# Cutting the width class of the fullest experts from 192 to 176 tokens in a routed decoder step

## The chip, the cores and the metric

The kernel runs on one core of one Trainium2 chip. The metric is the device time of one execution in microseconds (us); where several runs are shown, their median.

## The reference

The reference is one step of a small decoder for 288 tokens: 256 of a prompt and 32 of eight samples. Layer 0 has attention beside a delta-rule mixer and a dense SwiGLU. Layer 1 has a causal pooling mixer and then a mixture of eight experts, of which every token takes two. Only that last part is touched here:

```python
def moe_ffn(h, router_w, router_b, wg, wu, wd):
    logits = jnp.einsum('btd,de->bte', h, router_w).astype(f32) + router_b
    top_v, top_i = lax.top_k(logits, TOP_K)               # TOP_K = 2
    gates = jax.nn.softmax(top_v, axis=-1)
    combine = jnp.einsum('btk,btke->bte', gates, jax.nn.one_hot(top_i, N_EXPERTS, dtype=f32))
    for e in range(N_EXPERTS):                             # 8 experts, 1024 -> 3584 -> 1024, float32
        y = y + combine[..., e:e + 1] * swiglu(h, wg[e], wu[e], wd[e])
```

288 tokens with two experts each make 576 places. Evaluated on the inputs that the case sets up, the reference's router gives the experts 0 to 7 these numbers of tokens: 42, 28, 174, 137, 65, 37, 43, 50.

## The kernel before

The expert part begins at about 750 us. The vector engine (DVE) counts the tokens of each expert and works out a plan (`moe_plan`, L993): a list of `ITEMS` work items. An item is one expert with at most `CAP` of its tokens. `NE` = 8 items belong to the experts, and `MORE` = (576 - 1) // `CAP` items stand by for experts with more than `CAP` tokens; an item of that second sort that gets no tokens is empty, and every engine steps over it. With `CAP` = 192, `MORE` is 2 and `ITEMS` is 10.

An item has one of three widths. Up to `HALF` = 64 tokens it is light: the tokens are the stationary operand of TensorE and the weights stream past (`light_round`). Above that it is heavy: 128x128 blocks of weights are stationary and the tokens stream (`heavy_round`), either `MID` = 144 columns or, above 144 tokens, `CAP` columns (`by_kind`, L916). The width is that of the class, not the number of tokens. So an expert of 145 tokens and one of 192 stream the same number of columns.

Each expert's weights (44 MB) come in four rounds. A round brings six tiles (gate, up and down, each in two parts, 11 MB) into a ring of six places in SBUF. The SP queue issues each tile's DMA as soon as the matmuls have used the tile before it in that place (`moe_round`, L897). The plan puts items into slots: item 0 alone, then pairs of one heavy and one light item whose rounds alternate (heavy round, light round), then the items left over. All engines run the same loop over `ITEMS` slots (`Fori(0, ITEMS)`: L931 on TensorE, L776 on ACT, L859 on DVE, L1103 on SP), read the slot's word (`slot_of_plan`, L732) and do nothing where it holds no item.

In a heavy round TensorE runs 2 x 7 x 8 matmuls for gate and up (`hidden`) and 8 x 7 for down. A float32 matmul appears in the trace as two instructions, so a heavy round has 336 of them. ACT applies the SiLU (L771), DVE multiplies (L852). Before each slot ACT copies the next tokens to `xe_few` and `xe` (`take_tokens`, L739); the copy to `xe` is always `CAP` columns (L747). When a heavy item ends, TensorE turns its sums to rows (`heavy_rows`, L728) and ACT stores them to a table in DRAM (`rows_stored`). Rows are stored by item, in `CAP`- or `MID`-row blocks.

At the end GpSimd (POOL) waits for the last stored rows, gathers each token's two rows with six indirect DMAs (L2737), ACT weights them (L2135, three blocks) and DVE adds them up (L2630 to L2632, three operations for each of three blocks), and SP stores the result. ACT and DVE reach these lines only after they have gone through all `ITEMS` slots of their loops.

Of the kernel before, what the change touches and what calls it, by code (L numbers as in the profile page):

```python
# [28 lines left out]
PAGE, NPG, PAST = 128, 2, 256  # L29
FF = 2816  # L30
NE, FE = 8, 3584
CAP, MID, HALF = 192, 144, 64
MORE = (2 * N - 1) // CAP
ITEMS = NE + MORE
PBUF = 15
# [243 lines left out]
def build_program(nc, a, y_p, y_s, k_p, k_s, v_p, v_s, lf_p, lf_s, st_p, st_s, sh_p, sh_s, pool_p, pool_s):  # L279

    ctx = ExitStack()
    with ctx:
# [60 lines left out]
        R = Region(other)  # L343
# [12 lines left out]
        R = Region(other)  # L356
        ktb_low = R.cut(2, HC, PAST + NT)
        assert R.at <= PV * N
        R = Region(other, PAL * N)
# [3 lines left out]
        R = Region(other, 5184)  # L363
# [9 lines left out]
        R = Region(other, 5184)  # L373
# [14 lines left out]
        R = Region(ring, EARLY * SLOT)  # L388
# [10 lines left out]
        R = Region(ring, W0)  # L399
# [5 lines left out]
        R = Region(ring)  # L405
# [17 lines left out]
        R = Region(low)  # L423
# [40 lines left out]
        R = Region(other)  # L464
# [12 lines left out]
        R = Region(other)  # L477
# [5 lines left out]
        few = Region(other, R.at)  # L483
        eaT_few = few.cut(SUBS, HALF)
        ea = few.cut(2, 512)
        eaT = R.cut(8, CAP)
        assert few.at <= R.at
        assert R.at >= FF_END
        gate_p = R.cut(D)
# [2 lines left out]
        R = Region(wide)  # L492
# [5 lines left out]
        R = Region(low)  # L498
# [2364 lines left out]
```

## Time and profile before

| | us |
|---|---|
| median of 3 runs | 1843.08 (1842.88 to 1846.43) |
| profiled execution | 1848.15, its span 1846.3 |
| TensorE (PE) busy in the span | 1691.4 (92%), granted clock 0.956 in the mean |
| VectorE busy | 363.8 (20%) |
| ScalarE busy | 231.3 (13%) |
| DMA | 480.25 MB, mean 260 GB/s |
| expert part | from about 750 to 1843 |

The span goes from the first instruction to the last. Busy shares are means over stages with different limits, so a stage is read by its own windows and by the chain of waits that ended last. The DMA share is the mean busy share of 16 engines, worked out from packet times; a saturated stretch reads about 1.04.

### The profile page before, as it was taken

The numbers are of one execution on the slowest core, as the hardware profiler recorded it, in microseconds if no ns is written. First come the engines' busy times: TensorE is split into PE (matmuls) and PEld (weight loads), VectorE is DVE, ScalarE is ACT, GpSimd is POOL, SyncE is SP. The second block draws the span as 40 slices with busy tenths as digits, with TensorE's granted clock in tenths as the row PEclk, the third lists the DMA queues.
The fourth block names the chain that finished last, engine by engine and source line by source line (L and its number), as shares of the span: only waits on it lengthen the run. The fifth ranks groups of instructions, "written<-read, shape, count | busy, mean of one in ns | idle before, by whom it ended". The sixth has DMA issues, their size and how long they took to land.

```text
span 1846.3 us, 28143 instructions
## 1 busy us (share of the span) xinstructions
PE 1691.4 (92%) x11184; PEld 1249.5 (68%) x11185; DVE 363.8 (20%) x778; ACT 231.3 (13%) x458; POOL 91.0 (5%) x142
## 2 busy tenths in 40 slices
PE   5999799889999995987999999999999999999874
PEld 3677677667777774732779797797788679777321
DVE  2226754420111147500000000100000100001102
ACT  2113333210000013200100000000000100000001
POOL 4000510100000004000000000000000000000001
PEclk8999898899999997788999999999999999999987
DMA  9762333733565553069968879699999989999995
GB/s 340 264 219 91 97 100 77 270 120 106 214 228 205 205 206 114 1 249 386 394 235 313 304 255 351 242 352 359 339 345 371 342 320 368 358 348 342 391 389 196
DMA packets 234979, 480.25 MB, mean 260 GB/s; under 512 B 16320, under 2 KB 90436, under 8 KB 234772
## 3 DMA queue, kind: packets, MB, share of 16 engines
q1 hardware_dynamic: 229259, 470.46, 70.9%
q0 software_dynamic: 4080, 5.44, 1.0%
q10 hardware_dynamic: 1568, 3.34, 0.5%
q8 instruction: 52, 0.85, 0.2%
q14 instruction: 20, 0.16, 0.0%
HBM read 472.13 MB, written 7.44 MB: 260 GB/s over the span
## 4 chain that ended last, share of the span: by engine, by line
PE 81%; DMA 7%; DVE 5%; SPq 3%; issue 2%; ACT 1%; ACTq 0%; DVEq 0%
PE bank L1122 80%; DMA ring<-in_moe_w_up 5%; DMA ring<-in_ada_w 1%; SPq L2772 1%; SPq L2779 1%; SPq L2754 0%; DVE wide L2175 0%; DVE wide L2596 0%; DMA ring<-in_state_rwkv 0%; PE bank L728 0%; DVE ring L2458 0%; PE bank L1308 0%; ACT other L761 0%; PE bank L1781 0%; SPq L2803 0%
## 5 line engine op out<-in xcount | busy, mean ns | idle before, releaser
L1122 PE MATMUL bank<-wide,ring 128*128 128x144 f32 (+4 forms) x4560 | 699.5, 320 | 16.6 <-DVE wide L2187 9.3
L1122 PEld LDWEIGHTS bank<-wide,ring 128*128 128x128 f32 (+2 forms) x4560 | 620.9, 184 | 100.1 <-issue 31.9
L1122 PE MATMUL bank<-ring 128*64 128x512 f32 (+4 forms) x1824 | 292.7, 475 | 38.9 <-DMA ring<-in_moe_w_up 26.0
L1122 PE MATMUL bank<-other,ring 128*128 128x144 f32 (+3 forms) x1760 | 275.4, 324 | 0.0
L1122 PEld LDWEIGHTS bank<-other,ring 128*128 128x128 f32 (+1 forms) x1760 | 251.5, 187 | 24.1 <-issue 5.0
L1122 PEld LDWEIGHTS bank<-ring 128*64 128x64 f32 (+2 forms) x1824 | 118.9, 147 | 193.6 <-issue 187.5
L1122 PE MATMUL bank<-ring,other 128*64 128x512 f32 x560 | 128.0, 596 | 8.4 <-ACT other L761 8.4
L834 DVE TENSOR_TENSOR other<-other,bank 64x512 f32<-64x512 f32 (+1 forms) x40 | 24.5, 613 | 442.1 <-ACT other L758 442.1
L852 DVE TENSOR_TENSOR other<-other,bank 128x288 f32<-128x288 f32 (+3 forms) x48 | 21.4, 446 | 350.9 <-PE bank L1122 324.7
L1122 PEld LDWEIGHTS bank<-ring,other 128*64 128x64 f32 x560 | 38.4, 137 | 75.5 <-issue 64.3
L1122 PEld LDWEIGHTS bank<-const,other 64*128 64x128 f32 (+3 forms) x624 | 55.0, 166 | 33.6 <-issue 28.4
L758 ACT ACTIVATE other<-bank 64x512 f32<-64x512 f32 (+1 forms) x40 | 21.6, 541 | 393.7 <-PE bank L1122 381.7
L771 ACT ACTIVATE other<-bank 128x288 f32<-128x288 f32 (+3 forms) x48 | 19.3, 404 | 360.8 <-PE bank L1122 349.0
L1122 PE MATMUL bank<-const,other 64*128 64x64 f32 (+4 forms) x624 | 62.3, 264 | 0.3
L1810 ACT ACTIVATE other<-bank 128x512 f32<-128x512 f32 (+6 forms) x71 | 35.8, 528 | 178.8 <-PE bank L1122 146.1
L1122 PE MATMUL bank<-ring,silucT 128*32 128x512 f32 x384 | 48.3, 635 | 5.6 <-DMA ring<-in_ada_w 5.6
L2733 POOL TENSOR_TENSOR small<-const 128x1 f32<-128x1 f32 x1 | 0.2, 193 | 1075.7 <-DMA expert_rows<-ring 1075.7
L2553 DVE TENSOR_TENSOR other<-other,bank 128x288 f32<-128x288 f32 x22 | 10.0, 454 | 163.6 <-PE bank L1122 163.6
L2091 ACT ACTIVATE other<-bank 128x288 f32<-128x288 f32 x22 | 9.0, 411 | 217.3 <-PE bank L1122 217.3
L1122 PE MATMUL bank<-other 128*128 128x288 f32 (+3 forms) x128 | 33.4, 438 | 2.5 <-DVE other L977 1.5
L761 ACT ACTIVATE other<-bank 128x256 f32<-128x256 f32 (+1 forms) x40 | 14.3, 358 | 159.4 <-PE bank L1122 159.4
L1122 PE MATMUL bank<-wide,const 128*128 128x288 f32 (+1 forms) x82 | 27.6, 479 | 4.0 <-ACT wide L1827 2.2
(361 smaller groups left out, 861.9 us busy)
## 6 DMA issues: line engine op xcount, KB each, us to landing
ring<-in_moe_w_gate SPq DMA_DIRECT2D x32, 2048.0 KB, 8.1
ring<-in_moe_w_up SPq DMA_DIRECT2D x32, 2048.0 KB, 12.7
ring<-in_moe_w_down SPq DMA_DIRECT2D x32, 2048.0 KB, 16.7
ring<-in_ada_w SPq DMA_DIRECT2D x24, 2048.0 KB, 11.3
ring<-in_moe_w_gate SPq DMA_DIRECT2D x32, 1536.0 KB, 11.1
ring<-in_moe_w_up SPq DMA_DIRECT2D x32, 1536.0 KB, 14.8
ring<-in_moe_w_down SPq DMA_DIRECT2D x32, 1536.0 KB, 16.5
ring<-in_w_in SPq DMA_DIRECT2D x5, 2048.0 KB, 9.2
```

What stands on the lines that cost most here:

```text
L758: act.activation(sg[0:HALF, part, 0:P * n], B[part][HALF:P, 0:P * n], ACT.Silu).then_inc(s("moe_silu"), 2)
L761: act.activation(eaT_few[:, j0:j0 + n, :], B[TURN + part][:, 0:n * HALF].rearrange("p (j q) -> p j q", j=n), ACT.Copy).then_inc(s("moe_sil ...
L771: act.activation(sg[:, p % 2, 0:w], B[2 * (p % 2)][:, 0:w], ACT.Silu).then_inc(s("moe_silu"), 3 if p == 3 else 1)
L834: dve.tensor_tensor(ea[0:HALF, part, 0:P * n], sg[0:HALF, part, 0:P * n], B[part][0:HALF, 0:P * n], ALU.mult)\
L852: dve.tensor_tensor(eaT[:, 2 * p:2 * p + n, 0:k], sg[:, p % 2, 0:n * k].rearrange("p (c q) -> p c q", c=n), B[2 * (p % 2) + 1][:, 0:n * k] ...
L1122: return pe.matmul(out, lhsT, rhs, start=start, stop=stop, skip_group_check=True)
L1810: me.give(act.activation(out, in_, ACT.Copy), sem)
L2091: me.give(act.activation(ffsilu[:, n % 2, :], banks[f"gate{n}"][:, 0:N], ACT.Silu), s("silu_ready"))
L2553: do(TT(ffact[:, i % 2, n % 4, :], ffsilu[:, n % 2, :], banks[f"up{n}"][:, 0:N], ALU.mult), s("act_ready"))
L2733: me.step(pool.tensor_tensor(small[:, 50:51], ident[:, 0:1], ident[:, 0:1], ALU.add), s("pool_chain"))
L2772: return sp.value_load(pages[0:1, NPG * q + j:NPG * q + j + 1], min_val=0, max_val=a["cache_fox_k"].shape[1] - 1)
L2779: sp.dma_start(dst, src).then_inc(s(sem), 16)
```

## The change

The width of the widest class goes from 192 to 176. `MORE` becomes (576 - 1) // 176 = 3 and `ITEMS` becomes 11. All that is sized by these follows: the columns of the wide heavy rounds, the token copy to `xe`, the limit above which an expert gets a second item, the tables of the plan, and one more trip of every slot loop. One buffer, `eaT`, is cut as 9 blocks instead of 8, since the other layout that shares its space (`eaT_few` and `ea`, 1472 columns) would not fit under 8 x 176 = 1408.

```diff
@@ -29,7 +29,7 @@
 PAGE, NPG, PAST = 128, 2, 256
 FF = 2816
 NE, FE = 8, 3584
-CAP, MID, HALF = 192, 144, 64
+CAP, MID, HALF = 176, 144, 64
 MORE = (2 * N - 1) // CAP
 ITEMS = NE + MORE
 PBUF = 15
@@ -483,7 +483,7 @@
         few = Region(other, R.at)
         eaT_few = few.cut(SUBS, HALF)
         ea = few.cut(2, 512)
-        eaT = R.cut(8, CAP)
+        eaT = R.cut(9, CAP)
         assert few.at <= R.at
         assert R.at >= FF_END
         gate_p = R.cut(D)
```

## Rows read from the trace of the kernel before

**Rows 1.** The page, 40 equal slices of the span, busy share in tenths.
```profile
PE   5999799889999995987999999999999999999874
DMA  9762333733565553069968879699999989999995
```

**Rows 2.** Groups by shape, from 800 us: count | busy us, mean ns | idle before, releaser.
```profile
L1122 PE MATMUL bank<-wide,ring 128*128 128x192 f32 x896 | 146.7, 326 | 3.0 <-issue 3.0
L1122 PE MATMUL bank<-other,ring 128*128 128x192 f32 x448 | 73.5, 326 | 0.0
L1122 PE MATMUL bank<-wide,ring 128*128 128x144 f32 x1792 | 223.3, 288 | 4.3 <-issue 4.3
L834 DVE TENSOR_TENSOR other<-other,bank 64x512 f32<-64x512 f32 x20 | 13.6, 680 | 332.9 <-ACT other L758 332.9
```

**Rows 3.** Windows of whole pair rounds: stretch, length, busy by engine, clock, DMA share, GB/s.
```profile
895.24:971.09 75.85, 72.53 (x430) 62.60 (x430) 3.24 (x6) 3.60 (x8) 0.00 (x0) 1.00 0.82 296
...
1122.32:1197.94 75.62, 75.20 (x443) 62.62 (x443) 6.56 (x13) 4.58 (x10) 0.00 (x0) 1.00 0.81 292
1265.39:1327.57 62.18, 61.76 (x443) 49.26 (x443) 3.58 (x7) 3.32 (x8) 0.00 (x0) 1.00 0.97 355
```

**Rows 4.** Windows of one heavy round's matmuls, 192 and then 144 columns.
```profile
1125.05:1179.85 54.80, 54.80 (x339) 54.58 (x337) 3.26 (x6) 2.79 (x6) 0.00 (x0) 1.00 0.80 290
1268.12:1309.48 41.36, 41.36 (x339) 41.22 (x337) 2.35 (x5) 1.52 (x4) 0.00 (x0) 1.00 1.01 371
```

**Rows 5.** Chain that ended last, around the first pair: start us, us, what.
```profile
892.17 1.50 ACT wide L747
893.67 1.57 issue
895.24 54.86 PE bank L1122 x336
950.10 2.90 issue
```

**Rows 6.** Windows of 4 us inside the first wide heavy round.
```profile
920.00:924.00 4.00, 4.00 (x27) 4.00 (x26) 0.00 (x0) 0.49 (x1) 0.00 (x0) 1.00 1.05 388
924.00:928.00 4.00, 4.00 (x26) 4.00 (x25) 0.56 (x1) 0.00 (x0) 0.00 (x0) 1.00 0.55 201
```

**Rows 7.** Windows of the last light expert's first and last round.
```profile
1715.57:1740.37 24.80, 22.16 (x106) 9.31 (x107) 1.92 (x3) 1.80 (x4) 0.00 (x0) 0.93 1.04 397
...
1796.84:1821.00 24.16, 22.79 (x106) 8.97 (x106) 1.91 (x3) 2.52 (x6) 0.00 (x0) 0.90 0.72 269
```

**Rows 8.** Timeline of the plan on DVE: start us, us, engine, line, operation.
```profile
757.94 0.37 DVE L1020 SCALAR_TENSOR_TENSOR low<-low 128x8 f32<-128x8 f32 x2
758.34 0.41 DVE L1022 TENSOR_TENSOR low<-low 128x240 f32<-128x240 f32 x1
759.39 0.17 DVE L1025 TENSOR_TENSOR low<-low,const 128x10 f32<-128x10 f32 x1
761.57 0.26 DVE L1038 TENSOR_TENSOR low<-low,const 128x100 f32<-128x100 f32 x1
```

**Rows 9.** Chain that ended last, from the plan to the first expert's matmuls.
```profile
768.58 0.47 DVE wide L1089
...
769.10 14.10 PE bank L1122 x46
783.19 7.85 issue
```

**Rows 10.** Chain that ended last, after the last expert: ACT's empty trips, then the sums.
```profile
1823.52 0.28 ACTq L734
...
1825.00 0.28 ACTq L734
...
1829.37 0.28 ACTq L734
...
1830.63 1.16 ACT wide L2135
...
1842.02 1.22 DVE wide L2632
```

**Rows 11.** Timeline after the last expert: the second block's weighting on ACT.
```profile
1834.17 1.15 ACT L2135 ACTIVATE wide<-wide,low 128x1024 f32<-128x1024 f32 x1 [2.40 <-DMA wide<-expert_rows,row_of]
```

## The prediction

> **What bounds the kernel now.** I read the page first, for the stages: PE is busy throughout, but the DMA line is as high as PE's in the expert part (the right 25 of the 40 slices), so either could set the pace there [rows 1]. The groups by shape say which experts there are. A heavy expert runs four rounds of 336 instructions, of which 224 are gate and up, so 896 instructions of 192 columns are one wide expert and 1792 of 144 columns are two middle ones; 20 light operations at four rounds make five light experts [rows 2]. That agrees with the reference's counts: 174 is wide, 137 and 65 are middle, five are light. So the slots are: item 0 alone, three pairs (the wide one first), one light item, and five empty slots of ten.
>
> Then the windows by round. A round with the wide expert lasts 75.6 us with PE busy 75.2 and DMA share 0.81; a round with a middle expert lasts 62.2 us with PE busy 61.8 and DMA share 0.97 [rows 3]. Both move the same bytes: 75.62 us x 292 GB/s = 22.1 MB. So TensorE sets the pace in all pairs, with much room for DMA beside the wide expert and little beside the middle ones. The light items alone are the other way round: 44 MB in 105.4 us at up to 397 GB/s, share 1.04 [rows 7]. Last I read the chain of waits, where four places touch this change: the plan, the first pair, and the end (below).
>
> **The change part by part.** *Narrower matmuls.* The heavy part of a wide round is 336 instructions in 54.80 us; of a middle round, the same 336 in 41.36 us, both with granted clock 1.00, the 2.4 GHz level [rows 4]. That is 163.1 and 123.1 ns each, 40.0 ns for 48 columns, or 0.833 ns per column: two passes per column at 2.4 GHz, with some 3 ns left over at either width. 176 lies between the two, so I interpolate: 336 x 16 x 0.833 ns = 4.48 us per round, four rounds, **-17.92 us**. The heavy part should take 50.32 us and the round 71.1 us. No other expert changes: 137, 65 and the light ones keep their widths, and with 174 tokens no second item is opened.
>
> Is there another bound underneath? DMA needs 22.1 MB / 397 GB/s = 56 us for a pair's round, and the middle pairs run at 62.2 us without a DMA wait in steady state, so 71.1 us is covered. If that cover were gone, the saving would be cut by what the transfers lack. The one place to look at is the wide expert's first round, which begins with a DMA backlog: the share is 1.05 up to 924 us and falls to 0.55 in 924 to 928 us [rows 6]. Its down matmuls begin after 224 of 336 instructions, at 895.24 + 36.6 = 931.8 us, after the change at 928.8 us; the light weights are needed at 950.1 us, afterwards at 945.6 us [rows 5, 6]. Their cover shrinks from 4 to 1 us and from 22 to 18 us. I take no loss and keep 4.48 us (this round's whole saving) as the bad end.
>
> All later work hangs on PE: tiles are issued as the matmuls release them, so the light phases, the middle pairs and the DMA-bound last item start earlier by the same amount. The last item keeps its length, since its transfers start when its places come free. The gap of 2.90 us after the first wide heavy part, put down to issue, does not recur at that size in rounds two to four [rows 3, 5]. It follows PE's first passage into the light code of a pair, so I leave it as it is.
>
> *Token copy.* `xe` is filled with 8 x 176 = 1408 columns instead of 1536. The copy takes 1.50 us; 128/1536 of it is 0.12 us [rows 5]. Only the one ahead of the wide item is on the chain. It may stay hidden if the first weights land as late as the copy ends. Between 0 and -0.12 us I take **-0.1 us**.
>
> *Plan.* It is on the chain: PE's second half of the token gather waits for DVE's copies behind the plan, and the first expert waits for the gather [rows 9]. `MORE` = 3 adds one operation at L1020: two of them take 758.34 - 757.94 = 0.40 us with their steps, so 0.20 us. Tables grow: 240 to 264 elements in two operations and 100 to 121 in three. An element costs (0.41 - 0.17) / 230 = 1.0 ns [rows 8]. That is 2 x 24 + 3 x 21 = 111 ns. Together **+0.3 us**, between 0 (if the 7.85 us gap of [rows 9] absorbs it) and 0.33.
>
> *One more empty trip.* After the last item's stores ACT goes through its five empty slots, from 1823.52 to 1829.37 us for the first four steps: 5.85 / 4 = 1.46 us a trip. Its first weighting then starts at 1830.63 us, and nine DVE operations follow without a gap until 1843.24 us [rows 10]. With `ITEMS` = 11 there are six. The chain passes through ACT's sequencer here, not through the gather, so the trip counts in full. It isn't absorbed later: the second block's weighting starts on its DMA at 1834.17 us and is done at 1835.3 us, just before DVE wants it; afterwards DVE wants it at about 1837.1 us [rows 11]. **+1.46 us**. The same trip on PE, DVE and SP ends before anyone waits for it, and POOL has no such loop.
>
> *The rest costs nothing.* ACT and DVE read 352 instead of 384 columns from PSUM in the wide rounds, beside matmuls that keep PE busy for the whole window [rows 4]; if that cover were gone, it would be a gain. The last stored block is 48 rows instead of 64, behind PE. `eaT` as nine blocks moves addresses only. No DMA is moved or added for these inputs, and no wait is added to a queue.
>
> Sum: -17.92 - 0.1 + 0.3 + 1.46 = **-16.3 us**. Against the profiled execution: span 1846.3 to 1830.0, time 1848.15 to 1831.9. That execution is 5.1 us above the median of the runs; all terms are differences inside it, so I subtract them from the median: 1843.08 - 16.3 = **1826.8 us**.
>
> **The rivals.** *Weight loads hold the pitch.* LDWEIGHTS is busy 54.58 of 54.80 us in the wide heavy part [rows 4]. If the loads set the spacing, fewer columns bring nothing and the added work remains: 1843.08 + 1.8 = 1844.8 us. Against it: the middle expert makes the same loads at 123 ns an instruction with the same full row, so the loads allow at least that pace, and 176 columns ask for only 150 ns. The Trainium skill, "Perfetto Trace Analysis", section "Identifying the Most-Contended Engine", would have one judge TensorE by that LDWEIGHTS share, which here reads full at both paces. The Trainium skill, "TensorE: Matmul & The Clock Gate", section "Back-to-back issue gap", gives sustained spacings of 81 ns at 128 columns and 131 ns at 512, set by loads and matmuls together. By that slope 16 columns would be worth 2.1 ns per pass; at two passes an instruction, as an estimate, 1344 x 4.2 ns = 5.6 us would be saved, not 17.9. The rows show the steeper slope, so I follow them.
>
> *Transfers take the first round.* If the backlog reaches the down tiles or the light weights, the first wide round stays as long as it is: -16.3 + 4.5 = -11.8, 1831.3 us. For it: 1 us of cover at the down tiles. Against it: the share has already dropped in that window, and those tiles were queued ahead of later ones.
>
> *The expert overflows* (the slower side). From 177 tokens on, an expert gets a second, light item in a slot of its own: four more DMA-bound rounds of 11 MB, priced by the last light item at 105.4 us [rows 7], less the empty trip that it fills. That is 1826.8 + 105.4 - 1.5 = 1930.7 us. It decides at one number: the fullest expert's count. The trace alone can't exclude it, as the wide class holds 145 to 192. The reference's count of 174 does, by two tokens.
>
> **How the numbers follow.** Chances: the forecast 0.88, the transfers 0.05, the weight loads 0.03, the overflow 0.04. The bounds of the terms run from -17.92 - 0.12 + 0 + 1.46 = -16.6 to -17.92 + 4.48 + 0.33 + 1.46 = -11.7, so 1826.5 to 1831.4 us. The three runs of before lie 3.6 us apart, so I add 2 us at either end and a little more below, for an issue gap that shrinks: 1824 to 1833.5 us. The forecast and the transfers lie inside; 0.07 is left out. A measurement of this kernel can tell about 0.2% (3.7 us) from no change: faster 0.93, same 0.03 (the weight loads), slower 0.04 (the overflow).
>
> **What would show it.** In the profile after: 1344 instructions of 176 columns and none of 192; a wide heavy part of about 50.3 us and a round of 71.1 us; middle rounds still at 62.2 us; six empty ACT trips of 1.46 us at the end; eight items with tokens. A heavy part of 54.8 us would speak for the weight loads, a DMA wait in the first wide round the transfers, a sixth light expert (24 light operations) the overflow. The forecast is wrong too if the gaps put down to issue change by microseconds, since nothing in the trace prices them.

## The result, and the profile after

The change makes the kernel faster, but by less than forecast: 1833.56 us (median of 3 runs, 1832.57 to 1834.23) against 1843.08. The ratio, estimated from all runs of both kernels, is 0.9942 with an interval of 0.992 to 0.9965 (the quotient of the two medians is 0.9948). A second comparison with more runs, below, gives 0.9937 (0.9922 to 0.9953). The forecast was 1826.8 us, 0.991, which lies outside both intervals; the measured time is 0.06 us above the upper end of its range. The profiled execution took 1833.56 us with a span of 1831.7 us.

The columns did what was expected. Groups by shape from 800 us in the trace after, to be set beside [rows 2]:

```profile
L1122 PE MATMUL bank<-wide,ring 128*128 128x176 f32 x896 | 134.7, 313 | 2.9 <-issue 2.9
...
L1122 PE MATMUL bank<-other,ring 128*128 128x176 f32 x448 | 67.5, 313 | 0.0
```

1344 instructions of 176 columns and none of 192: one wide expert, no ninth item. The windows of one heavy round's matmuls (length, busy by engine, clock, DMA share, GB/s), a wide one and a middle one, answer to [rows 4]:

```profile
1113.12:1163.50 50.38, 50.38 (x340) 50.18 (x340) 3.11 (x6) 2.63 (x6) 0.00 (x0) 1.00 0.86 315
1251.68:1293.04 41.36, 41.36 (x339) 41.22 (x338) 2.36 (x5) 1.52 (x4) 0.00 (x0) 1.00 1.01 370
```

50.38 us where the interpolation gave 50.32. The middle round is the same to the last digit. Whole pair rounds, beside [rows 3]:

```profile
893.18:968.12 74.94, 70.98 (x431) 58.46 (x431) 3.13 (x6) 3.50 (x8) 0.00 (x0) 0.95 0.84 300
968.12:1039.25 71.13, 70.71 (x442) 58.15 (x442) 3.82 (x7) 3.50 (x8) 0.00 (x0) 1.00 0.84 309
...
1248.95:1311.13 62.18, 61.76 (x443) 49.26 (x443) 3.58 (x7) 3.31 (x8) 0.00 (x0) 1.00 0.97 354
```

Here is the first difference. The second wide round (and the third and fourth alike) takes the forecast's 71.1 us. The first takes 74.9 us, only 0.91 us less than before instead of 4.48, and its mean clock is 0.95 where all others read 1.00. The chain of waits (start us, us, what) shows where, beside [rows 5]:

```profile
893.18 50.38 PE bank L1122 x336
943.57 3.54 issue
947.10 20.61 PE bank L1122 x94
```

The heavy part ends 4.5 us earlier relative to its start, as it should. Then the gap ahead of the light part is 3.54 us instead of 2.90, and the light part's 94 instructions take 20.61 us. Before, the same chain had them at 17.69 us, and the window right behind the gap had the clock at 1.00:

```profile
953.00 17.69 PE bank L1122 x94
953.00:957.00 4.00, 4.00 (x20) 1.69 (x22) 0.00 (x0) 0.00 (x0) 0.00 (x0) 1.00 0.76 308
```

The windows of the gap and the light part after the change show what slowed it, the clock:

```profile
943.57:946.20 2.63, 0.00 (x0) 0.00 (x0) 0.00 (x0) 0.00 (x0) 0.00 (x0) 1.00 0.48 109
946.20:947.10 0.90, 0.00 (x0) 0.03 (x1) 0.00 (x0) 0.00 (x0) 0.00 (x0) 0.50 0.92 373
947.10:953.02 5.92, 5.92 (x14) 1.88 (x16) 0.00 (x0) 0.00 (x0) 0.00 (x0) 0.50 0.42 170
953.02:967.70 14.68, 14.68 (x82) 6.43 (x78) 1.23 (x2) 1.46 (x3) 0.00 (x0) 1.00 0.65 231
```

The clock fell to 0.50, the 1.2 GHz level, while TensorE stood in the gap, and TensorE ran the first 5.92 us of the light part at that level. Half of 5.92 us is 2.96, about what the light part lost. PE is busy all the time and no DMA is waited for. So 0.64 us went to the gap and 2.92 us to the clock: 3.56 us of the 17.92.

What TensorE waits for in the gap, the profile calls issue. Two views of the trace say more. The light part begins with the light expert's gate and up tiles. The last of these was issued at 926.89 us (the down tiles, from 936.44 us on, are used later), and in a stretch before the gap, 935.8 to 936.9 us, no DMA packet moves at all. So these tiles had landed 7 us before the gap began:

```profile
926.89 0.37 SPq L915 DMA_DIRECT2D ring<-in_moe_w_up  x1
936.44 7.67 SPq L915 DMA_DIRECT2D ring<-in_moe_w_down  x2
DMA packets 0, 0.00 MB, mean 0 GB/s; under 512 B 0, under 2 KB 0, under 8 KB 0
```

And one of the DMA queues is of a kind that the profile calls instruction. In the window of the gap (943.5 to 947.1 us) it moves one packet of 16 KB; in the second and third round (968.12 to 1110.39 us), which have no gap, it moves none, and the view lists only the queue that carries the weights. The two lines, in that order:

```profile
q8 instruction: 1, 0.02, 1.9%
q1 hardware_dynamic: 20340, 44.02, 85.0%
```

The other terms came as forecast. The plan on DVE, beside [rows 8]:

```profile
755.86 0.57 DVE L1020 SCALAR_TENSOR_TENSOR low<-low 128x8 f32<-128x8 f32 x3
756.47 0.43 DVE L1022 TENSOR_TENSOR low<-low 128x264 f32<-128x264 f32 x1
```

One operation more and a longer table. From DVE's first copy of the counts to PE's second half of the gather it was 769.10 - 749.42 = 19.68 us and is 767.36 - 747.35 = 20.01 us: +0.33. And the end of the chain, beside [rows 10]:

```profile
1807.48 0.28 ACTq L734
...
1808.95 0.28 ACTq L734
...
1814.78 0.28 ACTq L734
...
1816.04 1.16 ACT wide L2135
...
1827.43 1.23 DVE wide L2632
```

Six trips of 1.46 us now. From DVE's last add of the last expert to the first weighting it was 1830.63 - 1820.13 = 10.50 us and is 1816.04 - 1804.10 = 11.94 us.

Set against each other stage by stage, the two traces give: plan +0.33; the rest of the gather and the first expert, to the token copy, -0.25; the wide pair, from that copy to its last row copy, 311.65 to 297.23 us, -14.4; the two middle pairs 0.0; the last light item +0.4; the end +1.45. The sum is **-12.5 us** (from DVE's first copy of the counts to its last add, 1093.8 to 1081.3 us), a ratio of 0.9932, within both measured intervals. The spans differ by 14.6 us; the 2.1 us left lie ahead of the plan (749.42 against 747.35 us), in code that the change doesn't touch, and the same point moves by microseconds between executions of other kernels below too.

### The profile page after: what moved, and what is told of

Its sections match the earlier page's. It is cut to its first block, busy times and chain, and to the rows that moved or that the text cites. A ratio compares the mean times of both kernels' runs of the same rounds, so it can differ in the third digit from the quotient of the medians.

```text
span 1831.7 us, 28188 instructions
## 1 busy us (share of the span) xinstructions
PE 1671.6 (91%) x11184; PEld 1228.8 (67%) x11185; DVE 362.6 (20%) x779; ACT 230.2 (13%) x458; POOL 90.2 (5%) x142
## 4 chain that ended last, share of the span: by engine, by line
PE 81%; DMA 7%; DVE 5%; SPq 3%; issue 2%; ACT 1%; ACTq 0%; DVEq 0%
PE bank L1122 79%; DMA ring<-in_moe_w_up 5%; DMA ring<-in_ada_w 1%; SPq L2772 1%; SPq L2779 1%; SPq L2754 1%; DVE wide L2175 0%; DVE wide L2596 0%; DMA ring<-in_state_rwkv 0%; PE bank L728 0%; DVE ring L2458 0%; PE bank L1781 0%; ACT other L761 0%; PE bank L1308 0%; SPq L2803 0%
## 5 line engine op out<-in xcount | busy, mean ns | idle before, releaser
L1122 PE MATMUL bank<-wide,ring 128*128 128x144 f32 (+4 forms) x4560 | 686.7, 317 | 16.5 <-DVE wide L2187 9.3
L1122 PEld LDWEIGHTS bank<-wide,ring 128*128 128x128 f32 (+2 forms) x4560 | 608.1, 183 | 100.0 <-issue 33.9
L1122 PE MATMUL bank<-ring 128*64 128x512 f32 (+4 forms) x1824 | 294.2, 477 | 40.4 <-DMA ring<-in_moe_w_up 26.8
L1122 PE MATMUL bank<-other,ring 128*128 128x144 f32 (+3 forms) x1760 | 269.4, 321 | 0.0
L1122 PEld LDWEIGHTS bank<-other,ring 128*128 128x128 f32 (+1 forms) x1760 | 245.5, 187 | 24.1 <-issue 5.0
L1122 PEld LDWEIGHTS bank<-ring 128*64 128x64 f32 (+2 forms) x1824 | 118.8, 147 | 196.2 <-issue 188.3
L1122 PE MATMUL bank<-ring,other 128*64 128x512 f32 x560 | 128.0, 596 | 8.4 <-ACT other L761 8.4
L1122 PEld LDWEIGHTS bank<-ring,other 128*64 128x64 f32 x560 | 38.4, 137 | 75.4 <-issue 64.3
L1122 PEld LDWEIGHTS bank<-const,other 64*128 64x128 f32 (+3 forms) x624 | 54.4, 165 | 34.3 <-issue 27.8
L1122 PE MATMUL bank<-const,other 64*128 64x64 f32 (+4 forms) x624 | 61.4, 262 | 1.0 <-DVE other L834 0.7
L1122 PE MATMUL bank<-ring,silucT 128*32 128x512 f32 x384 | 50.0, 653 | 5.9 <-DMA ring<-in_ada_w 5.9
L1122 PE MATMUL bank<-other 128*128 128x288 f32 (+3 forms) x128 | 33.2, 437 | 2.9 <-DVE other L977 1.8
L1122 PEld LDWEIGHTS bank<-other 128*128 128x128 f32 (+2 forms) x128 | 22.2, 205 | 12.5 <-issue 3.2
## 6 DMA issues: line engine op xcount, KB each, us to landing
ring<-in_moe_w_down SPq DMA_DIRECT2D x32, 1536.0 KB, 16.5
```

Source lines behind the costliest of these rows:

```text
L1122: return pe.matmul(out, lhsT, rhs, start=start, stop=stop, skip_group_check=True)
```

## The experiments

The theory after the result: the columns are worth 17.9 us, but the gap in the first wide pair is TensorE fetching code that it jumps to, and a gap of that size can let the clock fall; the narrower kernel happened to be on the wrong side. The rivals: an accident of one execution; weights not landed; columns worth less than computed.

**The changed kernel again, with more runs.** No edit.

> The changed kernel once more, beside the kernel before on the same chip. Reading of its first trace: the wide heavy parts gave 17.9 us, but the first pair's light part began after a longer gap (3.54 us instead of 2.90) at half clock and took 2.92 us more; with the empty trip (+1.46) and the plan (+0.3) the sum is -12.6 us, near 0.993 of the kernel before. Theory 'clock': the gap and the half clock at its end are there again, 0.993. Theory 'accident': this time the light part runs at full clock in about 17.7 us and the difference is near the forecast's -16.3 us, 0.991.

Measured 1833.57 us (6 runs) against 1844.47 us (18 runs), ratio 0.9937 (0.9922 to 0.9953). Its chain:

```profile
942.89 3.44 issue
946.34 20.69 PE bank L1122 x94
```

Both are there again, with the clock at 0.50 in the 3.7 us behind the gap. It isn't an accident of one execution. The difference of the medians, -10.9 us, lies between the -12.6 of this reading and the first comparison's -9.5; the interval (-8.7 to -14.4 us) holds the reading and leaves out the forecast's -16.3.

**The added work alone:** 192 columns, but eleven slots.

```diff
-MORE = (2 * N - 1) // CAP
+MORE = 3
```

> The kernel before (192 columns) with room for three more items instead of two: eleven slots, six empty trips. It isolates the work that the change adds. Forecast's terms: +1.46 us at the end (ACT's trip, six of 1.46 us ahead of the first weighting) and +0.3 us in the plan, together 1.8 us, 1.001 of the kernel before. Rival: the trip is hidden behind the gathers, then +0.3 us or nothing.

Measured 1845.76 us, ratio 1.0005 (0.9996 to 1.0014): +1.3 us by the medians, with an interval that holds 1.8 us and also nothing. The trace is finer: from the last add to the first weighting it is 12.0 us, as in the changed kernel, against 10.5 us before. The term of the forecast stands by the trace, the timing alone couldn't show it. The first wide round of this kernel repeats the one of before:

```profile
944.98 2.79 issue
947.77 17.68 PE bank L1122 x94
```

**A width in between.**

```diff
-CAP, MID, HALF = 176, 144, 64
+CAP, MID, HALF = 184, 144, 64
```

> The width in between, 184 columns, also eleven slots. All theories: heavy part of a wide round 54.80 - 2.24 = 52.56 us, 8.96 us less in four rounds, and 1.8 us more for plan and trip. Theory 'clock decides by the gap': if the gap ahead of the first light part stays below about 3 us the light part is at full clock and the sum is -7.2 us; if it is 3.5 us as with 176 columns, the light part takes 2.9 us more and the sum is -3.6 us. Forecast's reading (no such effect): -7.2 us either way.

Measured 1839.31 us, ratio 0.9968 (0.9956 to 0.998), -5.2 us beside the same runs of before. The heavy part takes 52.62 us (expected 52.56). Its chain:

```profile
947.77 2.94 issue
950.71 19.38 PE bank L1122 x94
```

The gap stayed below 3 us and the light part was slowed all the same, by 1.7 us. Here the clock fell only 1.0 us after the gap's end, at 951.70 us, and was at 0.50 until 955.11 us. So this kernel fell between the two cases that were expected: the slope per column is confirmed, but the gap's length alone doesn't tell the clock.

**The two heavy bodies in the other order** in TensorE's program, so that the wide body lies directly ahead of the light code.

```diff
+        def by_kind_last(engine, many, body):
+            with engine.If(many < 1):
+                body(MID)
+            with engine.Else():
+                body(CAP)
...
-                            by_kind(pe, many, lambda k: heavy_round(pe, mm, turn, k, heavy))
+                            by_kind_last(pe, many, lambda k: heavy_round(pe, mm, turn, k, heavy))
```

> The changed kernel with the two heavy bodies in the other order in TensorE's program, the middle width first and the wide one second, so that the light code follows directly behind the wide body. The computation is the same. Theory 'code': the gap ahead of the first pair's light part is TensorE fetching code that it jumps to; now there is no jump, the gap falls from 3.5 to under 0.5 us, the clock stays at 1.00, the light part takes 17.7 us: 6 us less in that round. In exchange the first middle pair now jumps and may get a gap of about 3 us in its first round. Theory 'weights': the gap is a wait for the light expert's weights and stays at 3.5 us wherever the code lies.

Measured 1834.08 us, ratio 0.9945 (0.9931 to 0.9959): no faster. But the gap has left its place:

```profile
891.24 7.92 issue
899.16 1.83 PE bank L1129 x5
900.99 3.40 issue
904.39 69.28 PE bank L1129 x425
```

(L1129 is L1122 of the other kernels.) Heavy part and light part of the first wide round now follow each other without a gap, the light part in 17.7 us. In exchange the jump over the middle body, which now comes ahead of the wide one, costs 7.92 and 3.40 us where the changed kernel has 1.62, and the heavy part starts at a clock of 0.50 (904.39 to 908.40 us). So the gap goes with the jump. Against the theory 'weights' this kernel says little by itself, since it reaches its light part later (at about 956 us); that theory falls by the row above, in which the tiles had landed. The first middle pair, which was expected to get a gap, got none.

**A second copy of the light code** directly behind the wide body, at both widths.

```diff
-                        with pe.If(held > 0):
-                            by_kind(pe, many, lambda k: heavy_round(pe, mm, turn, k, heavy))
-                        with pe.If(light > 0):
-                            light_round(pe, mm, turn + both)
+                        with pe.If(many > 0):
+                            heavy_round(pe, mm, turn, CAP, heavy)
+                            with pe.If(light > 0):
+                                light_round(pe, mm, turn + both)
+                        with pe.Else():
+                            with pe.If(held > 0):
+                                heavy_round(pe, mm, turn, MID, heavy)
+                            with pe.If(light > 0):
+                                light_round(pe, mm, turn + both)
```

> The changed kernel (176 columns) with a second copy of TensorE's light code, laid directly behind the wide heavy body, so that neither body of a wide pair is reached over the middle body. Same computation. Theory 'code, then clock': the gap ahead of the first wide pair's light part (3.4 to 3.5 us) falls below 0.5 us, the clock stays at 1.00 there, and the light part takes 17.7 instead of 20.6 us: 6 us less than the changed kernel, about 1844.5 - 18.5 = 1826 us, unless the new copy moves a fetch gap to another place as the swapped order did. Rival 'the time was lost elsewhere': the round gets no shorter and the total stays near 1833.5 us.

> The kernel before (192 columns) with the same second copy of the light code. Its gap was 2.8 to 2.9 us and the clock did not fall, so only the gap is to be won: -2.5 us, about 1842 us. Set against the 176-column version of this layout it gives the change without the gap: theory 'code, then clock' expects the two to differ by the forecast's -16.3 us; the rival, that the columns are worth less than 17.9 us, expects them to differ by about 11 us as the kernels on record do.

Measured 1841.01 us at 176 columns, ratio 0.9974 (0.9965 to 0.9983), and 1857.93 us at 192, ratio 1.0069 (1.0055 to 1.0083). In totals both expectations failed: the layout costs some 13 us at 192. The chain at 176 shows both what was won and what was paid:

```profile
778.21 12.89 issue
...
897.26 69.67 PE bank L1127 x430
...
1253.51 4.84 issue
```

The first wide round is again without a gap, but TensorE's way to the first expert's code took 12.89 us instead of 7.9, and a new gap of 4.84 us stands between the first and the second round of the first middle pair. The 69.67 us are also 1.7 more than the 50.4 + 17.6 of an undisturbed round: at 898.68 to 902.09 us the clock was at 0.50, which the kernel with 192 columns did not have there. The two kernels differ by **-16.9 us**, near the forecast's -16.3 and away from the rival's -11.

**A prefetch hint** for the jump, with the code in its own order, at both widths.

```diff
-                            by_kind(pe, many, lambda k: heavy_round(pe, mm, turn, k, heavy))
+                            only = [pe.engine]
+                            pe.br_eq(many, 0, on_true="round_mid", on_false="round_cap")
+                            with nc.body("round_cap", valid_engines=only):
+                                loc = pe.mark_branch_hint_location()
+                                heavy_round(pe, mm, turn, CAP, heavy)
+                                pe.br("round_end").branch_hint(loc)
+                            with nc.body("round_mid", valid_engines=only):
+                                heavy_round(pe, mm, turn, MID, heavy)
+                                pe.br("round_end")
+                            nc.switch_bb("round_end")
```

> The changed kernel, code in its own order, with one instruction more on TensorE: at the start of the wide heavy body a prefetch hint names the branch that jumps from its end over the middle body to the light code. Theory 'code, then clock': the gap ahead of the first wide pair's light part falls from 3.5 us to under 1 us, the clock stays at 1.00, the light part takes 17.7 us and the first round about 68.5 us instead of 74.9: some 6 us less than the changed kernel, about 1827.5 us or 0.991 of the kernel before, which is the forecast. Rival 'not the fetch': the gap stays, the time stays near 1833.5 us.

> The kernel before (192 columns) with the same prefetch hint. Its clock did not fall at this place, so at most its gap of 2.8 to 2.9 us goes: -2.5 us, about 1842 us. With the hint in both, theory 'code, then clock' expects the two widths to differ by the forecast's -16.3 us; the rival that the columns are worth less expects about -11 us.

Measured 1831.60 us at 176, ratio 0.993 (0.9916 to 0.9943), and 1848.14 us at 192, ratio 1.0017 (1.0007 to 1.0026). The chain at 176:

```profile
891.30 68.00 PE bank L1131 x430
...
1181.99 4.74 issue
```

The gap is gone in this round and with it the slow clock: 68.00 us for heavy and light part are 50.4 + 17.6. The light part begins 50.3 us after the heavy part's start, where the changed kernel's began after 53.9 us, so a wait for weights would have stayed. The edit also writes the If and Else as explicit branches, and no run has these without the hint; that the hint itself did it is not shown apart from them. At 192 columns the same piece is

```profile
890.76 72.48 PE bank L1131 x430
```

72.48 us: exactly 4.48 us more, the forecast's figure for a round. But each has a new gap of 4.7 us in the first middle pair, four instructions into the middle body, where both kernels had none without the hint. Behind it the clock is at 0.50 for 3.2 us at 176 columns and for 5.7 us at 192. So the hint moved most of the cost, as the copy did: by the medians, taken at different times, 2 us faster than the changed kernel instead of 6, and 3.4 us slower than before at 192. The total at 176 is nearer to the rival's 1833.5 than to the 1827.5 of the theory; it is the trace that decides for the theory. The two widths differ by **-16.5 us**.

**Slot loops that end at the last slot with an item**, in two layouts.

```diff
+            do(TT(planf[:, EXPERT, ITEMS:], planf[:, ROW, ITEMS:], pairs, ALU.subtract))
...
-            with act.Fori(0, ITEMS) as i:
+            live = act.value_load(plan[0:1, 2 * NPLAN - 1:2 * NPLAN], min_val=1, max_val=ITEMS)
+            with act.Fori(0, live) as i:
```

(The same for DVE.)

> As the 176-column version with the second copy of the light code, and the slot loops of ACT and DVE end at the last slot that holds an item; one more operation in the plan gives the number. The six empty trips of 1.46 us at the end go. ACT's first weighting then waits for the first gathered block instead, and the last DVE operations for the second and third block, which in the trace land at about 10 and 13 us after POOL begins to gather. Expected -1.5 to -3 us beside that version; if the trips were no part of the end, no change (+0.2 us for the plan).

> The changed kernel with the prefetch hint, and with the slot loops of ACT and DVE ended at the last slot that holds an item. The end of the kernel then hangs on the gathered blocks instead of ACT's six empty trips. Expected 2 to 3 us less than with the hint alone, as in the other layout (1841.0 to 1838.1 us): about 1825 us. Rival: the end is set by the gathers as before and nothing is won.

Measured 1838.13 us with the second copy (0.9961, 0.9947 to 0.9974) and 1829.95 us with the hint (0.9917, 0.9903 to 0.993): 2.9 and 1.7 us less than without it. With the hint the expected 2 to 3 us were missed by a little, and the expected 1825 us by 5, as the hint itself had won less. ACT's weightings in the first of the two now wait for the gathered blocks:

```profile
1819.89 1.15 ACT L2143 ACTIVATE wide<-wide,low 32x1024 f32<-32x1024 f32 x1 [9.78 <-DMA wide<-expert_rows,row_of]
...
1824.36 1.15 ACT L2143 ACTIVATE wide<-wide,low 128x1024 f32<-128x1024 f32 x1 [3.32 <-DMA wide<-expert_rows,row_of]
...
1827.30 1.15 ACT L2143 ACTIVATE wide<-wide,low 128x1024 f32<-128x1024 f32 x1 [1.79 <-DMA wide<-expert_rows,row_of]
```

From the last expert's last add to the end the hinted kernel takes 24.6 us with six empty trips and 23.0 us without any, so the trips were part of the end, but only 1.6 of their 8.8 us are above what the gathers allow. The version with the hint is the fastest here, for these inputs, whose fullest expert has 174 tokens.

**An overflow.** 160 columns; `eaT` has ten blocks.

```diff
-CAP, MID, HALF = 176, 144, 64
+CAP, MID, HALF = 160, 144, 64
-        eaT = R.cut(9, CAP)
+        eaT = R.cut(10, CAP)
```

> 160 columns: the expert with 174 tokens overflows, and its 14 tokens over become a ninth item, a light one in a slot of its own (eleven items, six slots used). The forecast's price for an overflow: +105.4 us for four transfer-bound rounds, and the narrower wide rounds give 32 x 1.12 = 35.8 us, so 1844.5 - 35.8 + 105.4 + 0.3 = 1914 us, or some 4 us more with the gap at half clock. If light items were cheaper than the last one's row, for instance because its loads overlap others, 1880 us or less.

Measured 1929.07 us in one run, +84.8 us beside the runs of before. Groups by shape show the sixth light item:

```profile
L834 DVE TENSOR_TENSOR other<-other,bank 64x512 f32<-64x512 f32 x24 | 16.3, 680 | 389.7 <-ACT other L758 389.7
```

24 operations instead of 20. The stage of the last light items grew from 106.7 to 220.2 us, so the item cost 113.5 us, not 105.4: a round between others takes 28.2 us here (from 1707.66 to 1735.91 us, say), where the row that was used for the price has a first round of 24.80 and a last one of 24.16 us. The expected 1914 to 1918 us is short by that; for the rest, a few microseconds, there is only this one execution. Its wide round again had the gap, the longest (3.99 us), but a light part of 19.33 us, less slow than at 176.

The gap, what goes before it and what follows, from the chains, the DMA queues and the windows. The packet of the table is the one of the instruction queue. Its start is read from the view of the queues over short stretches, and is counted from the start of the gap:

| kernel | columns | packet's start, us | gap, us | light part at clock 0.50, us | light part, us |
|---|---|---|---|---|---|
| eleven slots alone | 192 | -0.73 | 2.79 | 0 | 17.68 |
| before | 192 | -0.61 | 2.90 | 0 | 17.69 |
| in between | 184 | -0.59 | 2.94 | 3.4 | 19.38 |
| after, again | 176 | +0.03 | 3.44 | 6.1 | 20.69 |
| after | 176 | -0.05 | 3.54 | 5.9 | 20.61 |
| overflow | 160 | +0.55 | 3.99 | 3.4 | 19.33 |
| hint | 176 | none in a gap | none | 0 | 17.6 |

Two things come out of it. In all six traces with the gap, TensorE goes on 3.4 to 3.6 us after the packet's start (2.90 + 0.61, for example, or 3.99 - 0.55). The packet itself takes 1.0 to 1.1 us in all of them. Together with the rounds that have neither packet nor gap, this says that the gap is the wait for code, and that it is longer at 176 and 160 columns because the packet starts later relative to the end of the heavy part. And the light part loses half of the time that it ran at 0.50, whatever the length of the gap.

## Why the prediction was right, and where it wasn't

*Narrower matmuls:* the price per column was right. 50.38 us a heavy part against 50.32, three of four rounds shorter by 4.49 us, and 4.48 us between the hinted kernels. In the two layouts in which this gap is gone at both widths the whole change comes to -16.5 and -16.9 us, near the forecast's -16.3. What these layouts lose elsewhere isn't quite equal at the two widths (the stretches at 0.50 differ by 2.5 and 3.4 us, so the losses by 1.3 and 1.7), so the totals bear the forecast out to one or two microseconds; the 4.48 us a round are the sharper evidence.

*The step that failed* is the sentence on the gap of 2.90 us: "so I leave it as it is". It was treated as a constant, and the forecast didn't ask what stands behind it. It is the wait for a packet of code, which started 0.61 us before the heavy part's end at 192 columns and 0.05 us before it at 176. So the gap grew by 0.64 us; the clock fell in it, and the light part paid 2.92 us. With this the sum is -16.3 + 3.6 = -12.7 us, where the traces' stages give -12.5. The prediction named the issue gaps as what could make it wrong, but gave them no chance, and room in its range (half a microsecond) only for a gap that shrinks. That the range reached to within 0.06 us of the result is luck: it is owed to a loss of 4.48 us that was priced for transfers.

*The rival on transfers in the first round* named the right place and nearly the right size (-11.8 us), for the wrong reason: no weights are waited for in that round. The kernel with the hint removes the loss of that round and moves the same weights.

*The rival on weight loads* falls, since the heavy part went from 54.80 to 50.38 us with the same loads. LDWEIGHTS is busy 50.18 of 50.38 us at 176 columns and was 54.58 of 54.80 at 192: the share reads full at either pace, so it tells nothing about headroom here. By the Trainium skill, "TensorE: Matmul & The Clock Gate", section "Back-to-back issue gap", the sustained slope would have saved about 5.6 us, as the prediction estimated from it; the trace shows 17.9, and the trace decides. The other formula in that section of the Trainium skill, N / 2.4 + 2.5 ns for an isolated matmul at the full clock, gives 149.2 ns for an instruction of two passes at 176 columns, as an estimate, if the 2.5 ns are counted once; measured are 50.38 us / 336 = 149.9.

*Plan, copy, trip:* +0.33, -0.11 (1.50 to 1.39 us) and +1.46 us by the trace, against 0.3, -0.1 and 1.46. The timing of the added work alone (+1.3 us) can't tell 1.8 from 0.

*The overflow* didn't happen, as the reference's count said; its price was 8 us too low, taken from a row whose first and last rounds are shorter than one between others.

*Open:* why the packet of code starts later, relative to the end of the heavy part, at 176 and 160 columns than at 192 and 184; no run varied that by itself. Open too is what the clock falls on exactly: it fell in the gap at 176 columns, 1.0 us behind it at 184 and not at all at 192, and it stayed low longer after 3.44 us than after 3.99. And the medians of the two direct comparisons (-9.5 and -10.9 us) stay 1.6 to 3 us short of the traces' -12.5, which lies inside both intervals.

## What to carry to other kernels

A width that lies between two measured ones can be priced from the slope between them, and that price held to 1%. But a gap that the profile puts down to issue is not a constant: ask what code TensorE jumps to there, look whether the DMA queue of the instruction kind moves a packet in it and what the clock does behind it, and put a few microseconds of it into the range. When code is moved to get rid of such a gap, look for the next first jump: three layouts here removed this one, and all three paid at another place.

## What the runs showed of the hardware

The first jump of TensorE over a heavy body, in the wide pair, cost 2.8 to 4.0 us, and nothing in the later rounds of that pair. It ended 3.4 to 3.6 us after the start of a 16 KB packet on a DMA queue of the instruction kind, in six traces of four widths. Another order of the code or a second copy of the light code moved such gaps: ahead of the wide body it was 7.9 us, ahead of the first expert 12.9 instead of 7.9. The kernel with the prefetch hint had no gap where there were 3.5 us, and one of 4.7 us elsewhere. A gap of 2.94 to 3.99 us in the first wide pair came with 3.4 to 6.1 us of the light part at 0.50 of the clock and a loss of half of that; 2.79 and 2.90 us at the same place came with none. An empty trip of a slot loop costs ACT's sequencer 1.46 us.
